# 32 unused bytes ahead of a two-block transformer kernel's SBUF tiles: where the operands of its matmuls stand modulo 64 bytes

## The chip, the cores and the metric

The kernel runs on one core of a Trainium2 chip. The metric is device time in microseconds (us), median of several executions of the same program. TensorE (PE) multiplies, VectorE (DVE), ScalarE (ACT) and GpSimd (POOL) do the rest, SyncE (SP) issues most of the transfers.

## The reference

1,024 tokens of width 1,024, float32, pass through two blocks of two layers each. Cut to what matters here:

```python
for l in range(2):                     # first block
    h = rms_norm(x, pre_norm_g[l])
    aq, ak, av, ag, bq, bk, bv, bg = split(h @ w_in[l])          # 3,328 columns
    oa = diff_attention(...)           # 4 heads, bias, softmax(c=0) - lam * softmax(c=1)
    ob = gqa_attention(...)            # 8 query heads on 2 key heads
    x = x + rms_norm(concat(ya, yb) @ w_out[l], post_norm_g[l])
for l in range(2):                     # second block
    u, v, z_a, q, k, val, z_b, q_idx, k_idx, w_idx = split(modulated(layer_norm(x)) @ w_in_2[l])
    score = sum_h w_idx * relu(q_idx @ k_idx.T)                  # top 256 keys of each query
    y_b = silu(z_b) * attention over the chosen keys
    x = layer_norm(ALPHA * x + gate * (concat(y_a, y_b) @ w_out_2[l]))
```

## The kernel before

Every large product is made of three matmuls of a reduced float32 type: each factor is split into a high half and the rest (`hh` and `hl` for the rows, `w_hi` and `w_lo` for the weights, and so on), and high x high, high x low, low x high are added in PSUM. One matmul has a stationary operand of 128x128, loaded into the array, and a moving operand of 128x512 (in some groups 128x256) that streams past it. The trace names a matmul `ps<-moving,stationary`: `ps<-w_hi,hl` moves weights past rows.

The stages of one layer of the first block: the input projection (line L751, seven groups of columns, eight chunks of 128 features each; each chunk is 24 matmuls, eight PSUM banks by three terms), the differential attention with the grouped one beginning in its shadow (lines L1448 to L1502 and L1100 to L1145), and the closing phase (`multiply` at L1855: output weights past the rows of one token tile, 48 matmuls for a tile; then norms, transposes L1870, and the first matmuls of the next layer, L1885). The second block: index projection (L2157), index scores (L2655), the projection of the rest beside the search for the 256th largest score (L2516 on PE, the search on DVE, L2341 to L2426), attention (L1100 to L1145), closing phase (L1855).

Chunks of weights go round a ring of four. Two of the four slots are tiles that outlive a layer (`w_early`, and `w_first` with their two halves), the other two are `w_raw`, `w_hi` and `w_lo` of the phase. So L751 and L2157 alternate: two chunks (48 matmuls) from `w_first`, two chunks from `w_hi` and `w_lo`. In L2516 and L1855 all weights come from the phase's own tiles.

Where the tiles stand. `hh`, `hl`, `w_early`, `w_first` and `o_raw` are allocated from the right end of SBUF, everything else from the left, each at the next multiple of 32 bytes:

```python
    hh = c.enter_context(nc.sbuf_tensor(unique("hh"), [P, K, S], F32R, side="right"))
    halves = c.enter_context(nc.sbuf_tensor(unique("w_first"), [P, 2, EARLY, BANK], F32R, side="right"))
```

Offsets in bytes within a partition, as the built program has them; every slice that a matmul reads begins a multiple of 512 bytes behind its tile's start:

| tiles | offset before | modulo 64 before | modulo 64 after |
|---|---|---|---|
| hh, hl (rows, split) | 196576, 163808 | 32 | 32 |
| w_early, w_first (weights, right) | 159712, 151520 | 32 | 32 |
| w_hi, w_lo of L751 | 105536, 109632 | 0 | 32 |
| w_hi, w_lo of L2157 | 138368, 142464 | 0 | 32 |
| w_hi, w_lo of L2516 | 115840, 121984 | 0 | 32 |
| o_w_hi, o_w_lo of L1855 | 85056, 117824 | 0 | 32 |
| a_rows, a_values, a_attn_t_*, a_prob, b_*, x_*, ident | for one, 203840 | 0 | 32 |
| i_queries (moved past: w_first) | 23616 | 0 | 32 |

Call a matmul **matched** when its moving operand and the stationary operand loaded while it runs stand alike modulo 64, and **mixed** when they don't. Before, `w_first` with `hh` or `hl` is matched (32 and 32), attention is matched (0 and 0), and `w_hi`, `w_lo`, `o_w_hi`, `o_w_lo` with `hh` or `hl` are mixed.

Of the kernel before, what the change touches and what calls it, by code (L numbers as in the profile page):

```python
# [26 lines left out]
P = 128  # L27
# [24 lines left out]
def unique(name):  # L52

    _named[name] = _named.get(name, 0) + 1
    return name if _named[name] == 1 else f"{name}_{_named[name]}"
# [75 lines left out]
def clear_stale(nc):  # L131
    with nc.Block() as block:
        @block.sync
        def _(sp):
            for s in Phase.stale:
                sp.sem_clear(s)
    for s in Phase.stale:
        nc.release_semaphore(s)
    Phase.stale = []
# [54 lines left out]
def build(nc, a, out):  # L194

    with ExitStack() as ctx:
        def sb(name, shape, dt=F32, c=ctx):
            return c.enter_context(nc.sbuf_tensor(unique(name), shape, dt))

        ps = ctx.enter_context(nc.psum_tensor("ps", [P, 8, BANK], F32))  # L200
        ident = sb("ident", [P, P])
        ones_mean = sb("ones_mean", [P, P])
        nhalf = sb("nhalf", [P, 1])
        env = dict(ps=ps, ident=ident, ones_mean=ones_mean, nhalf=nhalf, sb=sb,
                   xcur=nc.dram_tensor("xcur", [S, D], F32, kind="Internal").ap(),
                   bias_rows=nc.dram_tensor("bias_rows", [A_HEADS, 2 * S], F32, kind="Internal"),
                   bias_tiles=nc.dram_tensor("bias_tiles", [A_HEADS * P, 2 * S - P], F32, kind="Internal").ap(),
                   gates=nc.dram_tensor("gates", [2, 8, P, BANK], F32, kind="Internal").ap(),
                   ada_sums=nc.dram_tensor("ada_sums", [DEPTH, P, 3 * D], F32, kind="Internal").ap(),
                   gate_rows=nc.dram_tensor("gate_rows", [DEPTH, P, D], F32, kind="Internal").ap(),  # L210
                   mod_cols=sb("mod_cols", [P, DEPTH, 2, K]), ones=sb("ones", [P, P]),
                   b_ada_cols=sb("b_ada_cols", [P, DEPTH, 2, K]), cond=sb("cond", [P, K]), g_cols=sb("g_cols", [P, DEPTH, K]), neg_lam=sb("neg_lam", [P, DEPTH]),
                   g_sub=sb("g_sub", [P, DEPTH]), qk_gain=sb("qk_gain", [P, DEPTH, 2, HD]),
                   rope2=sb("rope2", [P, T, 2, HD]),
                   bias_ready=nc.alloc_semaphore("bias_ready"))
        first = ctx.enter_context(ExitStack())
        env["cos_sin"] = sb("cos_sin_t", [P, T, 2, HD], c=first)
        hs = ExitStack()
        hh, hl = both_halves(nc, hs)
        early = early_chunks(nc, a, hs, "w_in", 0, 2048)  # L220
        opening_phase(nc, a, env, a["x"], env["g_cols"][:, 0, :], hh, hl, early)
        for l in range(DEPTH):
            hs, hh, hl, early = first_layer(nc, a, env, l, hs, hh, hl, early, a["x"] if l == 0 else env["xcur"],
                                            env["xcur"])
        first.close()
        for l in range(DEPTH):
            hs, hh, hl, early = second_layer(nc, a, env, l, hs, hh, hl, early, out if l == DEPTH - 1 else env["xcur"])
        hs.close()
        clear_stale(nc)
# [1703 lines left out]
def both_halves(nc, c):  # L1933
    hh = c.enter_context(nc.sbuf_tensor(unique("hh"), [P, K, S], F32R, side="right"))
    hl = c.enter_context(nc.sbuf_tensor(unique("hl"), [P, K, S], F32R, side="right"))
    return hh, hl


def early_chunks(nc, a, c, name, l, c0):

    tile = c.enter_context(nc.sbuf_tensor(unique("w_early"), [P, EARLY, BANK], F32, side="right"))
    halves = c.enter_context(nc.sbuf_tensor(unique("w_first"), [P, 2, EARLY, BANK], F32R, side="right"))
    return Early(nc, tile, lambda ch: a[name][l, ch * P:(ch + 1) * P, c0:c0 + BANK], halves)
# [821 lines left out]
```

## Time and profile before

| what | value |
|---|---|
| median of 3 runs (lowest, highest) | 3019.06 us (3018.59, 3022.52) |
| span of the profiled execution | 3016.2 us |
| time around the span, by the median | 2.9 us |
| TensorE's mean granted clock | 0.953 of full |
| PE busy | 2663.9 us, 88% |
| DVE, ACT, POOL busy | 67%, 52%, 38% |

The span runs from the first to the last instruction; the profiled execution has no time of its own beside it, and the difference to the median is what lies around the span. Matmuls overlap in the pipeline, so the duration of one in the profile (some 400 ns) is not what it costs: the distance from its start to the start of the next one is. A matmul stream's cost is therefore read here as the length of a stretch divided by the number of matmuls that begin in it.

### The profile page before, as it was taken

The page shows a single profiled execution, that of the slowest core. Times are in us where ns is not written, and L with a number is a line of the kernel's source. Part 1 is how long each engine was busy: PE and PEld are TensorE (multiplying, and loading weights), DVE is VectorE, ACT ScalarE, POOL GpSimd, SP SyncE. Part 2 cuts the span into 40 slices and gives each one's busy share as a digit, 9 for nine tenths or more (in the row PEclk, how much of TensorE's full clock was granted, in tenths as well). Part 3 has the DMA queues.
Part 4 walks back from the last instruction along what each step waited for, and adds up shares of the span by engine and source line. Part 5 has one row for each costly group of instructions (what it writes and reads, how often), then busy time and mean ns, then how long its engine had stood idle before and what let it go on. Part 6 is the DMA issues. An engine that isn't in the chain of part 4 may idle for free. (4 is left out here: it accounts for less than half of the span.)

```text
span 3016.2 us, 41560 instructions
## 1 busy us (share of the span) xinstructions
PE 2663.9 (88%) x14032; PEld 2088.5 (69%) x14032; DVE 2026.1 (67%) x4312; ACT 1563.8 (52%) x3035; POOL 1160.5 (38%) x987
## 2 busy tenths in 40 slices
PE   6999888899999997979999897997889897997887
PEld 5877665677878775656777685776667685776666
DVE  4472487798544724867884358997767349997766
ACT  4221366788432114757872317684864317674851
POOL 0100177665101003865641002983842003983841
PEclk9999999999999998989999999997999899997999
DMA  4443210100424421001013101110032101110022
GB/s 127 118 141 103 96 41 8 43 1 21 140 70 146 129 79 57 21 8 43 1 60 136 51 20 31 44 46 25 1 122 81 62 22 25 46 43 25 2 91 84
DMA packets 90751, 181.94 MB, mean 60 GB/s; under 512 B 12552, under 2 KB 27912, under 8 KB 90504
## 3 DMA queue, kind: packets, MB, share of 16 engines
q1 hardware_dynamic: 74124, 150.69, 15.7%
q10 hardware_dynamic: 16416, 28.61, 3.3%
q8 instruction: 111, 1.82, 0.3%
q14 instruction: 100, 0.82, 0.1%
HBM read 149.87 MB, written 33.33 MB: 61 GB/s over the span
## 5 line engine op out<-in xcount | busy, mean ns | idle before, releaser
L1397 POOL TENSOR_SCALAR a_prob<-a_prob,a_ratio 128x1024 f32<-128x1024 f32 x64 | 71.9, 1123 | 510.0 <-DVE a_ratio L1356 510.0
L2341 DVE TENSOR_SCALAR_CACHE_REDUCE select_rows<-masks,select_cuts 128x1024 bf16<-128x1024 int16 (+7 forms) x264 | 228.9, 870 | 0.2
L1855 PE MATMUL ps<-o_w_hi,hh 128*128 128x512 f32 x512 | 211.2, 413 | 9.6 <-DVE o_w_lo L1775 9.6
L1855 PE MATMUL ps<-o_w_lo,hh 128*128 128x512 f32 x512 | 206.5, 403 | 0.0
L1855 PE MATMUL ps<-o_w_hi,hl 128*128 128x512 f32 x512 | 205.8, 402 | 0.0
L751 PE MATMUL ps<-w_first,hh 128*128 128x512 f32 (+1 forms) x616 | 178.5, 376 | 19.4 <-DVE w_first L632 4.9
L1831 POOL TENSOR_TENSOR o_rstd<-o_rstd,nhalf 128x1 f32<-128x1 f32 x56 | 46.7, 834 | 385.2 <-DVE o_rstd L1712 226.4
L1068 POOL TENSOR_SCALAR b_prob<-b_prob,a_guest_small 128x1024 f32<-128x1024 f32 x128 | 144.1, 1126 | 128.0 <-DVE a_guest_small L1012 125.3
L1345 DVE CUSTOM_DVE_ANT_0 a_prob<-ps,a_bias 128x1024 f32<-128x1024 f32 x128 | 151.7, 1221 | 61.7 <-PE ps L1487 57.1
L1004 DVE CUSTOM_DVE_ANT_1 b_prob<-ps,a_guest_small 128x1024 f32<-128x1024 f32 x128 | 156.0, 1219 | 31.2 <-PE ps L1145 31.2
L987 DVE TENSOR_TENSOR a_attn_t_lo<-ps,a_attn_t_hi 128x512 fp32r<-128x512 f32 x256 | 163.7, 680 | 14.2 <-ACT a_attn_t_hi L934 13.7
L2516 PE MATMUL ps<-hh,w_hi 128*128 128x512 f32 x384 | 153.0, 398 | 13.8 <-POOL w_lo L2479 6.8
L940 ACT ACTIVATE b_prob<-b_prob,a_guest_small 128x1024 f32<-128x1024 f32 x128 | 147.6, 1153 | 30.5 <-DVE a_guest_small L1004 30.1
L934 ACT ACTIVATE a_attn_t_hi<-ps 128x512 fp32r<-128x512 f32 x256 | 139.3, 598 | 35.8 <-PE ps L1106 34.9
L1400 POOL TENSOR_TENSOR a_prob<-a_prob 128x1024 f32<-128x1024 f32 x64 | 152.7, 2386 | 5.3
L1300 ACT ACTIVATE a_prob<-a_prob,a_neg_max 128x1024 f32<-128x1024 f32 x128 | 146.0, 1148 | 16.5 <-DVE a_neg_max L1345 16.2
L2516 PE MATMUL ps<-hh,w_lo 128*128 128x512 f32 x384 | 152.5, 397 | 0.0
L2516 PE MATMUL ps<-hl,w_hi 128*128 128x512 f32 x384 | 152.3, 397 | 0.0
L567 ACT ACTIVATE w_hi<-w_raw 128x512 fp32r<-128x512 f32 (+1 forms) x54 | 32.4, 600 | 227.8 <-PE ps L751 223.4
L751 PEld LDWEIGHTS ps<-w_first,hh 128*128 128x128 f32 x616 | 112.3, 192 | 44.8 <-issue 10.0
L567 ACT ACTIVATE w_first<-w_early 128x512 fp32r<-128x512 f32 (+1 forms) x54 | 32.3, 600 | 213.0 <-PE ps L751 202.8
L1106 PE MATMUL ps<-ident,b_prob 128*128 128x128 f32 x1024 | 139.3, 277 | 3.1 <-DVE b_key_stack L979 1.9
(380 smaller groups left out, 8111.5 us busy)
## 6 DMA issues: line engine op xcount, KB each, us to landing
w_early<-in_w_in SPq DMA_DIRECT2D x108, 256.0 KB, 2.8
ada_w<-in_w_ada ACTq DMA_DIRECT2D x96, 256.0 KB, 2.7
w_raw<-in_w_in SPq DMA_DIRECT2D x78, 256.0 KB, 2.8
ak<-gates SPq DMA_DIRECT2D x32, 256.0 KB, 3.7
xcur<-aq SPq DMA_DIRECT2D x16, 512.0 KB, 4.6
y<-xcur SPq DMA_DIRECT2D x16, 512.0 KB, 3.7
a_bias<-bias_tiles SPq DMA_DIRECT2D x8, 960.0 KB, 4.9
bq<-in_w_out SPq DMA_DIRECT2D x12, 512.0 KB, 3.8
```

Source lines behind the costliest of these rows:

```text
L751: mm = nc.tensor.matmul(o, lhs, rhs, start=(k == 0 and i == 0), stop=(k == K - 1 and i == 2))
L934: nc.scalar.activation(ath[:, kk % SLOTS, lo:], ps[:, bank(e), lo:], ACT.Copy).then_inc(th_done, 1)
L940: nc.scalar.activation(prob(g), prob(g), ACT.Exp, bias=nm[:, g % NS:g % NS + 1], scale=-1.0, accum_out=sums[:, g % NS:g % NS + 1]).then_in ...
L987: nc.vector.tensor_tensor(atl[:, kk % SLOTS, lo:], ps[:, bank(e), lo:], ath[:, kk % SLOTS, lo:].bitcast(F32), ALU.subtract).then_inc(tl_do ...
L1004: nc.vector.tensor_tensor_reduce(out=row_view(prob(g), g), in0=score_view(g), in1=added, scale=-1.0, scalar=3.0e38, op0=ALU.add, op1=ALU.m ...
L1068: nc.gpsimd.tensor_scalar(prob(b), prob(b), rr[:, b % NS:b % NS + 1], 0.5, ALU.mult, ALU.mult).then_inc(normed, 1)
L1300: nc.scalar.activation(row, row, ACT.Exp, bias=nm[:, g % NS, m:m + 1], scale=-1.0, accum_out=out).then_inc(exped, 1)
L1345: nc.vector.tensor_tensor_reduce(out=row, in0=scores_of(g, m), in1=bias, scale=-1.0, scalar=3.0e38, op0=ALU.add, op1=ALU.min, accum_out=nm ...
L1400: nc.gpsimd.tensor_tensor(row0(g), row0(g), row1(g), ALU.add).then_inc(combined, 1)
L1855: mm = nc.tensor.matmul(o, lhs, rhs, start=(k == 0 and i == 0), stop=(k == K - 1 and i == 2))
L2341: spare_free[z] = mark(nc.vector.tensor_scalar(spare[:, z, 0:(qb + 1) * P], values, against, None, op, ALU.add, accum_out=column(count_of, ...
L2516: mm = nc.tensor.matmul(ps[:, b, :], lhs, rhs, start=(k == 0 and i == 0), stop=(k == K - 1 and i == 2))
```

## The change

One tile of 128 partitions by 8 float32 values, 32 bytes, that nothing reads or writes, is allocated ahead of all tiles of the left side. Each of them moves up by 32 bytes; the tiles of the right side stay. The built program has the same 26,593 instructions in the same order on every engine; only addresses differ.

```diff
         ps = ctx.enter_context(nc.psum_tensor("ps", [P, 8, BANK], F32))
+        sb("left_edge", [P, 8])
         ident = sb("ident", [P, P])
         ones_mean = sb("ones_mean", [P, P])
```

## Rows read from the trace of the kernel before

**Rows 1.** The page: busy us, share of the span, instructions.

```profile
PE 2663.9 (88%) x14032; PEld 2088.5 (69%) x14032; DVE 2026.1 (67%) x4312; ACT 1563.8 (52%) x3035; POOL 1160.5 (38%) x987
```

**Rows 2.** Stages: stretch, us, busy us by engine, granted clock, DMA share, GB/s.

```profile
41.78:348.50 306.72, 296.03 (x1344) 242.90 (x1344) 127.56 (x241) 58.11 (x107) 13.54 (x1) 0.98 0.38 115
...
740.00:863.50 123.50, 115.09 (x530) 92.30 (x529) 64.95 (x96) 65.79 (x110) 17.32 (x22) 0.99 0.30 107
...
1700.00:1807.00 107.00, 104.50 (x538) 88.27 (x536) 41.53 (x84) 16.41 (x37) 0.00 (x0) 0.99 0.15 40
...
1864.30:2056.10 191.80, 182.03 (x768) 143.28 (x768) 189.36 (x574) 128.83 (x334) 167.31 (x126) 1.00 0.18 47
```

**Rows 3.** PE in order of time around a change of ring slots in L751.

```profile
1134.46 0.40 PE L751 MATMUL ps<-w_hi,hl 128*128 128x512 f32 x1
1134.70 0.63 PE L751 MATMUL ps<-w_first,hh 128*128 128x512 f32 x2
```

**Rows 4.** PE alone in stretches of one kind of matmul: stretch, us, busy (xcount), clock, DMA.

```profile
1123.49:1134.70 11.21, 11.21 (x49) 1.00 0.00 0
1134.70:1145.62 10.92, 10.92 (x49) 1.00 0.00 0
1749.26:1760.50 11.24, 11.24 (x49) 1.00 0.10 23
1760.50:1771.43 10.93, 10.93 (x50) 1.00 0.12 26
753.64:796.58 42.94, 42.94 (x185) 1.00 0.46 164
...
1675.56:1679.24 3.68, 3.68 (x17) 1.00 0.00 0
1795.59:1801.34 5.75, 5.75 (x51) 1.00 0.00 0
1789.95:1795.59 5.64, 5.64 (x51) 1.00 0.01 3
...
95.92:101.67 5.75, 5.75 (x50) 1.00 0.65 180
```

**Rows 5.** PE groups by shape: count, busy, mean ns of one, idle before.

```profile
L1855 PE MATMUL ps<-o_w_hi,hh 128*128 128x512 f32 x512 | 211.2, 413 | 9.6 <-DVE o_w_lo L1775 9.6
L2516 PE MATMUL ps<-hh,w_hi 128*128 128x512 f32 x384 | 153.0, 398 | 13.8 <-POOL w_lo L2479 6.8 <-ACT y L2265 4.3 <-ACT q L2265 2.7
L1106 PE MATMUL ps<-ident,b_prob 128*128 128x128 f32 x1024 | 139.3, 277 | 3.1 <-DVE b_key_stack L979 1.9 <-DVE a_attn_t_lo L987 0.7 <-DVE b_query_stack L979 0.4
L1487 PE MATMUL ps<-a_rows 64*128 64x512 f32 x768 | 115.0, 435 | 21.9 <-DVE a_neg_max L1345 18.2 <-DVE a_rows L1323 2.8
L1145 PE MATMUL ps<-b_key_stack,b_query_stack 64*128 64x512 f32 x768 | 107.5, 411 | 11.3 <-DVE a_guest_small L1004 10.4
L751 PE MATMUL ps<-w_hi,hl 128*128 128x512 f32 x256 | 102.0, 399 | 0.0
L751 PE MATMUL ps<-hl,w_hi 128*128 128x512 f32 x128 | 50.7, 396 | 0.0
L2157 PE MATMUL ps<-w_hi,hl 128*128 128x512 f32 x128 | 50.7, 396 | 0.0
```

**Rows 6.** DVE near the end of L2516's stage, in order of time.

```profile
2044.41 1.47 DVE L2424 SCALAR_TENSOR_TENSOR select_rows<-select_rows,select_counts,masks 128x384 f32<-128x384 f32 x1
2060.19 0.89 DVE L2424 SCALAR_TENSOR_TENSOR v_rows<-v_rows,select_counts,masks 128x640 f32<-128x640 f32 x1
```

**Rows 7.** Splitting a weight chunk on DVE, slots at 32 and at 0.

```profile
L632 DVE TENSOR_TENSOR w_lo<-w_raw,w_hi 128x512 fp32r<-128x512 f32 x46 | 31.8, 692 | 133.4 <-ACT w_hi L567 133.4
L632 DVE TENSOR_TENSOR w_first<-w_early,w_first 128x512 fp32r<-128x512 f32 x46 | 31.8, 692 | 121.3 <-ACT w_first L567 121.3
```

**Rows 8.** A burst of attention products, PE in order of time.

```profile
700.93 0.39 PE L1123 MATMUL ps<-a_attn_t_hi,b_values 128*128 128x512 f32 x1
701.16 0.40 PE L1124 MATMUL ps<-a_attn_t_lo,b_values 128*128 128x512 f32 x1
```

## The prediction

> **What bounds the kernel now.** I read the page first: PE is busy 88% of the span, the next engine 67% [rows 1]. A busy share says nothing about single stages, so I cut the span into stages [rows 2]: PE is busy 296.0 of 306.7 us in the first input projection, 115.1 of 123.5 in a closing phase, 104.5 of 107.0 in the index projection. There a shorter matmul shortens the kernel. In L2516's stage DVE is busy 189.4 of 191.8 us and PE 182.0: there DVE's search ends last. Attention, the rest of the time, is matched before and after.
>
> The question is then whether the distance between two matmuls hangs on where their operands stand. The kernel itself holds the comparison, since its ring alternates between slots at 32 and at 0 modulo 64. I took from the order of time the instants at which L751 passes from one kind of slot to the other; one such border is shown, at 1134.70 [rows 3]. Between borders there are two chunks, 2 x 24 = 48 matmuls that begin (the view counts one or more that were still running too). All at the granted clock of 1.00, the 2.4 GHz level, without one idle moment [rows 4]:
> - L751, mixed (w_hi, w_lo past hh, hl): 11.21 us, 233.5 ns each; matched (w_first past hh, hl): 10.92 us, 227.5 ns each.
> - L2157, mixed: 11.24 us, 234.2 ns; matched: 10.93 us, 227.7 ns.
> - L1855, mixed, 184 in a row: 42.94 us, 233.4 ns.
>
> So the same shapes from the same instruction differ by 6.0 ns (11.21 - 10.92 = 0.29 us over 48) and 6.5 ns (0.31 over 48). L2157's mixed tiles stand at 138,368 and the matched ones at 151,520, so it is hardly the end of SBUF that counts. It is either the place modulo 64 or a coarser relation (below).
>
> **The change part by part.**
> - *The new tile.* No instruction touches it; cost nothing.
> - *L751.* Mixed matmuls of 512 columns become matched: w_hi and w_lo give three groups of 256 in the form that moves weights and three of 128 in the form that moves rows [rows 5] (one of each is shown), 1,152 in all. 1,152 x 6.0 ns = 7.0 us.
> - *L2157.* Three groups of 128 [rows 5]: 384 x 6.5 ns = 2.5 us.
> - *L1855.* Three groups of 512 [rows 5]: 1,536 x (233.4 - 227.5) = 9.1 us. But in three of the four closing phases the stream is broken by transposes, and a short matched run is dearer: L1885, 16 matched matmuls in 3.68 us, 230 ns each [rows 4]. About 24 restarts of ten matmuls or so at 2.5 ns and what the transposes break on top: I take off 1 us. 8.1 us.
> - *Groups of 256 columns.* Here matched is no gain: in L2157 5.75 us for 48 matched against 5.64 mixed, in L751's mixed ones it would save nothing either, 5.75 [rows 4]. 192 matmuls in L2157 by 2.3 ns: a loss of 0.4 us.
> - *L2516.* Three groups of 384 and three of 128 [rows 5] (one is shown), 1,536 matmuls by about 6 ns are 9.2 us on PE, but DVE ends last there [rows 2]. The cover is DVE's search; with that gone the gain would be all 9.2. A second-hand gain: DVE's last operations run beside POOL's splitting, one of 384 elements takes 1.47 us then, and one of 640 elements takes 0.89 us when POOL has stopped [rows 6]. POOL is paced by PE late in the stage, so its last split comes earlier, by up to 3 us of the stage's PE gain of 4.6 a layer (some is lost where PE waits for POOL early on). Half of that at most reaches DVE in each of two layers. Between 0 and 3 us, I take 1.
> - *Attention, transposes, index scores.* Moving and stationary operands move together and stay matched (L2655 goes from mixed to matched, in pairs of 64 rows that wait for ACT). Cost nothing by the relation; both ends below.
> - *DVE, ACT, POOL, DMA.* A weight chunk's split takes 692 ns on DVE with all operands at 32 and 692 ns with all at 0 [rows 7]. Nothing.
>
> Sum: 7.0 + 2.5 + 8.1 - 0.4 + 1.0 = 18.2 us. The profiled span of 3016.2 becomes 2998.0; with the 2.9 us around it that the median shows, 3001 us. A difference of 0.2%, 6 us, is about what a measurement of this kernel can tell from no change.
>
> Here the Trainium skill speaks against the change. Its page "SBUF — State Buffer", section "Who interferes with whom", gives TensorE two independent read ports, one for the moving operand and one for the weight load, and says that PE never waits on anyone; by that rule addresses would not matter, and the time would be 3019. The rows do not agree: 11.21 against 10.92 us for the same 48 matmuls.
>
> **The rivals.**
> 1. *The relation is coarser than 64 bytes, so nothing or little is gained.* hh and w_first stand a multiple of 4,096 bytes apart; after the change hh and o_w_hi (85,088) are 111,488 apart, which is a multiple of 128 but not of 256. hh and w_hi of L2157 (138,400) are 58,176 apart, a multiple of 64 but not of 128. If 128 counts, L2157's 2.5 us stay away: 3003 to 3004. If 256 or more counts, all stay away: 3019. For it: the mixed groups of 256 columns are not alike, 5.64 us in L2157 and 5.75 in L751 [rows 4], and their tiles stand differently modulo 128. Against: at 512 columns both mixed places cost nearly the same, 234.2 and 233.5. The page's rule ends at the same 3019.
> 2. *Slower: 32 itself is a bad place for short bursts.* No row has a transpose, a pair of 64-row score matmuls or a short product with both operands at 32 in attention. Place: the attention stages. The three largest groups alone, L1106, L1487 and L1145, hold 1,024 + 768 + 768 = 2,560 such matmuls [rows 5], of 14,032 in all [rows 1]; of the others I put 1,600 beside them, an estimate. If each of the 4,160 paid the step of 6.0 ns and all lay on the path, that is 25 us: 3001 + 25 = 3026. It decides above 18.2 / 4,160 = 4.4 ns each. Against it: short matched runs at 32 in L1885 take 230 ns [rows 4], and at 0 in attention the distance is 0.23 us [rows 8].
> 3. *Faster still: 32 is a good place whatever the other operand does.* The same 4,160 matmuls gain; half of them lie under waits for DVE. At 3 ns, the most I would grant, 6 us more: 2995. The same two rows speak against it.
> 4. *L2516's gain gets through after all*, because POOL's and DVE's contention shrinks more than I take: 3 instead of 1 us, 2999. It belongs to the forecast's own spread.
>
> **How the numbers follow.** Forecast, with rival 1's milder half and rival 4: 0.73, own range 2996 to 3008 (the L1855 term halved by restarts gives 3005, the index term gone 3003). No gain (rival 1's other half, or the page's rule): 0.17, 3015 to 3023. Slower: 0.07. Faster still: 0.03. The likeliest alone holds less than 8 in 10, so the range reaches over the case of no gain: 2994 to 3021. Faster by over 0.2%: 0.75; within: 0.18; slower: 0.07.
>
> **What would show it.** In the profile after: L751's stretches of 48 from w_hi take 10.9 us like those from w_first; L1855's 184 in a row take 41.9 us instead of 42.94; L2157's 10.9 instead of 11.24 (if 11.2, the grain is 128); L2516's stream is faster, and yet its stage no shorter than by a microsecond. Attention's stages keep their length. Wrong it would be if the mixed kind's 233 ns stay, or if attention's stages grow.

## The result, and the profile after

| | before | after |
|---|---|---|
| median | 3019.34 us (20 runs, 3011.03 to 3022.80) | 3010.57 us (20 runs, 3005.32 to 3022.32) |
| span of the profiled execution | 3016.2 us | 3007.9 us |
| mean granted clock in it | 0.953 | 0.956 |

Ratio 0.9974, 95% interval 0.9967 to 0.9982: the kernel is faster by 0.26%, some 9 us. The forecast was 18.2 us. 3010.6 lies between the forecast's own range (2996 to 3008) and that of no gain (3015 to 3023). In the changed kernel every line behind the new tile is one higher: L752, L1856, L2158, L2517.

The page of the changed kernel, as in [rows 1]:

```profile
PE 2650.3 (88%) x14032; PEld 2083.9 (69%) x14032; DVE 2025.9 (67%) x4312; ACT 1563.1 (52%) x3035; POOL 1160.4 (39%) x987
```

Only PE's busy time has moved, by 13.6 us; DVE, ACT and POOL work as long as before, as forecast. Its stages, with the columns and in the order of [rows 2], each from the same matmul to the same matmul as there (within one), and the second differential attention as a third line:

```profile
42.33:348.20 305.87, 295.18 (x1344) 242.62 (x1344) 127.60 (x241) 58.47 (x107) 13.54 (x1) 0.98 0.37 116
739.47:862.68 123.21, 114.70 (x531) 92.66 (x530) 64.97 (x96) 65.82 (x111) 17.32 (x22) 0.98 0.31 107
1158.90:1559.31 400.41, 352.24 (x2176) 261.48 (x2177) 322.45 (x637) 299.69 (x535) 251.59 (x207) 0.95 0.08 24
1695.98:1802.31 106.33, 103.83 (x537) 87.73 (x536) 41.44 (x84) 16.26 (x36) 0.00 (x0) 0.99 0.15 40
1859.64:2050.28 190.64, 179.98 (x768) 142.81 (x768) 188.20 (x573) 128.64 (x334) 167.76 (x126) 1.00 0.18 48
```

The attention stage of the kernel before, for the third:

```profile
1158.81:1563.04 404.23, 355.77 (x2176) 263.97 (x2177) 322.01 (x637) 300.01 (x535) 251.78 (x207) 0.94 0.07 24
```

The stages that were to gain most gain least: 306.7 to 305.9 us in the projection, 123.5 to 123.2 in a closing phase. The largest single difference, 3.8 us, is in an attention stage, where I expected none. Its granted clock is 0.95 instead of 0.94.

Now the stretches of [rows 4], PE alone, same columns. The first two are the last ring slots of L752 in the second layer (w_hi and w_lo, then w_first), then L2158 likewise, L2158's w_hi and w_lo in the group of 256 columns, and 185 matmuls of L1856 in a row:

```profile
1123.64:1134.84 11.20, 11.20 (x50) 1.00 0.00 0
1134.84:1145.73 10.89, 10.89 (x49) 1.00 0.00 0
1745.19:1756.39 11.20, 11.20 (x49) 1.00 0.10 23
1756.39:1767.30 10.91, 10.91 (x50) 1.00 0.12 26
1785.77:1791.23 5.46, 5.46 (x51) 1.00 0.01 3
753.16:796.15 42.99, 42.99 (x186) 1.00 0.46 163
```

This is the failure in one view. Everything is alike modulo 64 now, and L752 still needs 11.20 us for 48 matmuls from w_hi and w_lo beside 10.89 from w_first; L2158 11.20 beside 10.91; L1856 42.99 / 185 = 232.4 ns each. The prediction named 10.9, 10.9 and 41.9 for 184. The border at 1134.84, in order of time, is the one of [rows 3]:

```profile
1134.61 0.39 PE L752 MATMUL ps<-w_hi,hl 128*128 128x512 f32 x1
1134.84 0.63 PE L752 MATMUL ps<-w_first,hh 128*128 128x512 f32 x2
```

### The profile page after: what moved, and what is told of

It reads as the page before. It is cut to its first block and busy times, and to the rows that moved or that the text cites. A ratio compares the mean times of both kernels' runs of the same rounds, so it can differ in the third digit from the quotient of the medians.

```text
span 3007.9 us, 41560 instructions
## 1 busy us (share of the span) xinstructions
PE 2650.3 (88%) x14032; PEld 2083.9 (69%) x14032; DVE 2025.9 (67%) x4312; ACT 1563.1 (52%) x3035; POOL 1160.4 (39%) x987
## 5 line engine op out<-in xcount | busy, mean ns | idle before, releaser
L1856 PE MATMUL ps<-o_w_hi,hh 128*128 128x512 f32 x512 | 211.0, 412 | 9.7 <-DVE o_w_lo L1776 9.6
L1856 PE MATMUL ps<-o_w_lo,hh 128*128 128x512 f32 x512 | 206.3, 403 | 0.0
L1856 PE MATMUL ps<-o_w_hi,hl 128*128 128x512 f32 x512 | 206.1, 403 | 0.0
L752 PE MATMUL ps<-w_first,hh 128*128 128x512 f32 (+1 forms) x616 | 180.4, 379 | 19.5 <-DVE w_first L633 4.8
L2517 PE MATMUL ps<-hh,w_hi 128*128 128x512 f32 x384 | 152.4, 397 | 15.1 <-ACT y L2266 8.0
L2517 PE MATMUL ps<-hh,w_lo 128*128 128x512 f32 x384 | 151.3, 394 | 0.0
L2517 PE MATMUL ps<-hl,w_hi 128*128 128x512 f32 x384 | 150.6, 392 | 0.0
L752 PEld LDWEIGHTS ps<-w_first,hh 128*128 128x128 f32 x616 | 113.9, 194 | 44.8 <-issue 10.0
L633 DVE TENSOR_TENSOR w_lo<-w_raw,w_hi 128x512 fp32r<-128x512 f32 (+1 forms) x54 | 35.2, 653 | 158.8 <-ACT w_hi L568 158.1
```

Of the source, the lines that this page charges most:

```text
L752: mm = nc.tensor.matmul(o, lhs, rhs, start=(k == 0 and i == 0), stop=(k == K - 1 and i == 2))
L1856: mm = nc.tensor.matmul(o, lhs, rhs, start=(k == 0 and i == 0), stop=(k == K - 1 and i == 2))
L2517: mm = nc.tensor.matmul(ps[:, b, :], lhs, rhs, start=(k == 0 and i == 0), stop=(k == K - 1 and i == 2))
```

## The experiments

All medians below stand beside runs of the kernel before that were made on the same chip in turn with them. In what follows, **distance** is the offset of the stationary operand that is loaded next minus that of the moving operand, modulo 256. Before, it is 160 for L751's and L1855's weights moving past rows, 96 for L2157's and L2516's, 0 for w_first; a slot with rows moving past weights has the negative of it.

### Which distance counts

Four kernels, each with one unused tile of another size or in another place:

```diff
+        sb("left_edge", [P, 40])
         ident = sb("ident", [P, P])
```

That is left160; in left416 the tile has 104 values, in left352 88. right32 has it in both_halves instead, so that w_early and w_first move down and the left side stays:

```diff
     hl = c.enter_context(nc.sbuf_tensor(unique("hl"), [P, K, S], F32R, side="right"))
+    c.enter_context(nc.sbuf_tensor(unique("right_gap"), [P, 8], F32, side="right"))
```

**left160.** 

> The left edge is 160 bytes: L751's and L1855's weight tiles stand 256 modulo 512 from hh, L2157's and L2516's 192. If a grain of 256 bytes is enough, L751 and L1855 go to 227.5 ns; by theory A (grain 512) they stay at 230 to 234. By rival B nothing changes either, 3010 us.

**left416.** 

> The left edge is 416 bytes instead of 32; nothing else changes. The profile of the change showed that standing alike modulo 64 took the weight streams only from 233.5 to about 232.5 ns, not to 227.5. Theory A, the relation between moving and stationary operand counts at a grain of 512 bytes (w_first and hh stand a multiple of 512 apart): here w_hi, w_lo of L751 and o_w_hi, o_w_lo of L1855 also stand a multiple of 512 bytes from hh, so their streams go to 227.5 ns; 48 of L751 take 10.92 us, a long row of L1855 227.5 ns each; L2157 and L2516 (448 off) stay near 233. Time 15 us or so below before. Rival B, the region of SBUF counts (both operands high up): L751 and L1855 stay at 232 to 234 ns, time near 3010. Rival C, the grain is coarser than 512: as B.

**left352.** 

> The left edge is 352 bytes: L2157's and L2516's weight tiles stand a multiple of 512 bytes from hh, L751's and L1855's 64 off. Theory A: L2157's and L2516's streams go to 227.5 ns, L751's and L1855's stay at 231 to 234; since L2516's stage ends with DVE, the time is only 3 to 5 us below the change's with the same granted clock. Rival B: no stream changes.

**right32.** 

> No left edge; instead 32 unused bytes between hl and w_early on the right side, so w_early and w_first stand 32 bytes off hh and hl, still at the same end of SBUF. Theory A: the streams from w_first lose their 227.5 ns and run at 232 to 234 like the others; the projections get longer by about 6 ns x 1,400 matmuls, 8 us, time near 3027. Rival B (region): w_first's streams keep 227.5 ns and the time stays at 3019.

| kernel | distance in L751, L1855 | in L2157 | of w_first | median us | before us | ratio |
|---|---|---|---|---|---|---|
| left160 | 0 | 192 | 0 | 2995.57 | 3018.81 | 0.9915 (0.9899 to 0.9932) |
| left416 | 0 | 192 | 0 | 2995.20 | 3018.81 | 0.9915 (0.9900 to 0.9930) |
| left352 | 64 | 0 | 0 | 3014.36 | 3018.81 | 0.9981 (0.9971 to 0.9991) |
| right32 | 160 | 96 | 32 | 3024.53 | 3018.81 | 1.0011 (1.0001 to 1.0022) |

PE alone in left160: 48 matmuls from w_hi and w_lo in L752, the 48 from w_first behind them, and 167 in a row in L1856:

```profile
52.54:63.42 10.88, 10.88 (x50) 1.00 0.25 72
63.42:74.30 10.88, 10.88 (x50) 1.00 0.25 74
750.65:788.55 37.90, 37.90 (x168) 1.00 0.48 167
```

Here the two kinds of slot are equal, and L1856 takes 37.90 / 167 = 226.9 ns. The kernel gains 23 us, more than the forecast for the 32 bytes and more than the 15 us or so expected of left416. left352 has the good distance in L2158 (second line) and not in L752 (first):

```profile
52.17:63.37 11.20, 11.20 (x50) 1.00 0.24 70
1698.95:1709.85 10.90, 10.90 (x49) 1.00 0.58 170
```

Its streams are as expected of the relation, and its time isn't: 3014.4 us, where 3 to 5 us below the changed kernel's 3010.6 were expected at an equal clock. Its nine runs have a mean granted clock of 0.9497, the lowest of all kernels here; that goes with 3.5 us by the correlation worked out below, and the rest of the miss stays open.

right32 takes it from w_first, which stays at the same end of SBUF. First w_hi and w_lo, then w_first:

```profile
53.81:65.02 11.21, 11.21 (x49) 1.00 0.22 70
65.02:76.21 11.19, 11.19 (x49) 1.00 0.25 72
```

10.92 us has become 11.19. So w_first was not quick for its place or its history, but for its distance, and the theory of a good region of SBUF falls. left160 and left416 differ by 256 bytes and give the same time and the same streams: the distance counts modulo 256 (left160 alone rules out 512).

### Whose gain are the 9 us

The streams that I can add up in the changed kernel explain 3.6 us (below), and the largest difference was in attention. Two kernels divide the change: weights32 moves only the weight tiles and what stands behind them in their phases, rest32 moves everything else by 32 and the weights by 256, which leaves their distance as it was. The changed kernel ran again beside them, with all256, which brings every product of rows and weights to distance 0.

weights32, in the three phases with w_raw or o_w_hi (one is shown) and in second_layer for L2516's tiles:

```diff
+        sb("w_gap", [P, 8])
         wh = sb("o_w_hi", [P, K, D], F32R)
...
-            ring_at = -(-nc.sbuf_base // 32) * 32
+            ring_at = -(-nc.sbuf_base // 32) * 32 + 32
```

rest32 has the change's left_edge, a w_gap of 56 values (224 bytes) in the same places, and ring_at + 224. all256 has left_edge and the two tiles of statistics ahead of ident, and second_layer takes these:

```diff
+        sb("left_edge", [P, 24])
+        v_stats = [sb("v_mean", [P, T]), sb("v_var", [P, T])]
-        v_mean = sb("v_mean", [P, T], c=late)
-        v_var = sb("v_var", [P, T], c=late)
+        v_mean, v_var = env["v_stats"]
```

**after_again.** 

> The changed kernel once more, beside the two that divide it. Its time was 3010.6 against 3019.3 us. The streams that I can add up in its trace give 2.7 us (L751 1.0, L1855 1.4, L2157 0.3); the other 6 are either spread over the attention stages as less time at the lower clock, or the streams' gain by another route. Expected: 3008 to 3013.

**weights32.** 

> Only the weight tiles (w_raw, w_hi, w_lo of L751 and L2157, those of L2516, o_w_hi and o_w_lo) and what stands behind them in their phases move by 32 bytes; attention keeps its places of before. Theory A (the gain is the streams', 2.7 us, and the clock's change in attention belongs to the places of attention's own tiles): 3016. Theory B (the gain is all bought in the projections and closing phases, what the attention stages show follows from them): the same as the changed kernel, 3009 to 3013.

**rest32.** 

> The complement: everything on the left moves by 32 bytes, the weight tiles by 256, so that the streams stand to the rows as before modulo 256, and attention's tiles stand as in the changed kernel. Streams of L751, L1855 and L2157 at 233.4 to 234.2 ns as before. Theory A: 3013, some 6 us less than before. Theory B: 3019. If both halves gave nothing, the 8 us would be scatter between batches of runs.

**all256.** 

> 160 bytes at the left edge, 64 of them v_mean and v_var, which become permanent tiles, so that o_w_hi, w_hi of L751, w_hi of L2157 and w_hi of L2516 all stand a multiple of 256 bytes from the rows. Grain 256: L2157 from 234.2 to 227 ns as well, 384 x 7 = 2.7 us off the 2995.6 us of the kernel with 160 bytes; L2516's stream 227 ns, with DVE ending its stage: 2991 to 2994. The theory that only certain pairs of tiles are good and the rest luck: 2995 or more.

| kernel | median us | before us | ratio |
|---|---|---|---|
| after_again | 3011.59 | 3019.61 | 0.9978 (0.9969 to 0.9987) |
| weights32 | 3008.56 | 3019.61 | 0.9965 (0.9951 to 0.9978) |
| rest32 | 3019.22 | 3019.61 | 0.9990 (0.9980 to 1.0000) |
| all256 | 2993.72 | 3019.61 | 0.9918 (0.9905 to 0.9932) |

Theory A, that attention's own tiles bring the part that the streams don't, falls: with attention's tiles where they were, weights32 has the whole gain, and rest32, with attention's tiles moved, has next to none of it. PE alone in weights32 (L752, L1857) with the second differential attention as the third line:

```profile
53.05:64.25 11.20, 11.20 (x50) 1.00 0.24 70
754.62:793.43 38.81, 38.81 (x169) 1.00 0.47 163
1156.06:1556.14 400.08, 349.54 (x2177) 0.96 0.07 24
```

The same three in rest32 (L753 and L1858 there):

```profile
54.14:65.36 11.22, 11.22 (x50) 1.00 0.24 70
757.27:796.25 38.98, 38.98 (x169) 1.00 0.46 162
1158.26:1562.39 404.13, 355.71 (x2177) 0.94 0.07 24
```

The attention stage takes 400.1 us in weights32 at a granted clock of 0.96, and 404.1 in rest32 at 0.94, which is to 0.1 us the 404.23 of the kernel before. Its instructions are the same in both; its tiles stand where they stood before in weights32, and 32 bytes higher in rest32. With the medians above, that speaks against the places of attention's tiles. It does not show that the streams ahead decide it: each line is one execution, and left160 and ends64 (below), whose streams and distances are the same, differ here nearly as much. Their second differential attention, left160 first:

```profile
1149.20:1549.30 400.10, 352.20 (x2177) 0.95 0.07 24
1152.25:1555.67 403.42, 355.18 (x2176) 0.94 0.08 24
```

In all256, L753 and L1857, and L2159's first stretch from w_hi and w_lo as the third line:

```profile
54.42:65.30 10.88, 10.88 (x50) 1.00 0.24 72
752.58:790.46 37.88, 37.88 (x168) 1.00 0.49 167
1688.14:1699.04 10.90, 10.90 (x49) 1.00 0.55 170
```

Its time, 2993.7 us, is the shortest of all kernels here, 0.8% below before. It is 1.9 us below left160 by the medians, where the last step of L2157 to 227 ns was to give 2.7 us; the intervals of the two ratios overlap.

### Distance alone, and the operand that counts

left224 is left160 with 56 values, right128 is right32 with 32 values. ends64 has a right_gap of 16 values ahead of hh, so that everything on the right moves down, and a left_edge of 24. hl32 has two gaps around hl:

```diff
     hh = c.enter_context(nc.sbuf_tensor(unique("hh"), [P, K, S], F32R, side="right"))
+    c.enter_context(nc.sbuf_tensor(unique("right_gap"), [P, 8], F32, side="right"))
     hl = c.enter_context(nc.sbuf_tensor(unique("hl"), [P, K, S], F32R, side="right"))
+    c.enter_context(nc.sbuf_tensor(unique("right_gap"), [P, 56], F32, side="right"))
```

**left224.** 

> 224 bytes at the left edge: weight tiles of L751 and L1855 stand 192 modulo 256 from the rows, those of L2157 128. Grain 256 with the levels seen so far (192: 229.5 ns, 128: 232.4 to 233.2): L751 1,152 x 4.2 = 4.8 us, L1855 1,536 x 3.9 = 6.0, L2157 384 x 1 = 0.4, 11 us in all: 3008 at an unchanged clock, 3004 to 3010. The theory that only the exact multiple of 256 is better, and 229.5 belonged to L2516's stage alone: 3019.

**right128.** 

> Weights of the right side 128 bytes lower, all else as before: w_first stands 128 modulo 256 from the rows, w_hi and o_w_hi as before. If the distance modulo 256 decides: w_first's streams 232.4 to 233.2 instead of 227.4 ns, 1,536 x 5.4 = 8.3 us slower, 3027; clock as in the kernel with 32 bytes there (which was at 3024.5), perhaps 4 less: 3023 to 3028. If w_first is quick for its place or its history (it outlives the layer): 3019 and 227.4 ns, which the 32-byte gap already makes unlikely.

**ends64.** 

> Everything on the right 64 bytes lower and everything on the left 96 bytes higher: the distances between rows and weights are those of the kernel with 160 bytes at the left edge modulo 256 (0 for L751 and L1855, 192 for L2157 and L2516), but no tile stands where it stood there. If only distances count: 2995 to 2997 and the same stream times, 227 ns and 229.5. If the place itself counts: any of the other levels, up to 3019.

**hl32.** 

> hl stands 32 bytes lower than before against hh, w_first keeps its distance of 0 modulo 256 from hh. So in the streams of w_first past hh, hh, hl the stationary operand that is in the array and the one that is being loaded for the next matmul differ in place. If the one being loaded counts (the moving operand and the next weights are read at the same time): 233 ns only for the matmul with hh in the array and hl next, 227 for the two others. If the one in the array counts: 233 only for the matmul with hl in the array. Time about 3022.

| kernel | median us | before us | ratio |
|---|---|---|---|
| left224 | 3008.68 | 3018.94 | 0.9966 (0.9956 to 0.9976) |
| right128 | 3016.29 | 3018.94 | 0.9993 (0.9983 to 1.0003) |
| ends64 | 2996.71 | 3018.94 | 0.9930 (0.9915 to 0.9944) |
| hl32 | 3021.76 (one run) | 3018.94 | |

ends64, L752 from w_hi and w_lo, then w_first, then L2159 from w_hi and w_lo:

```profile
52.44:63.32 10.88, 10.88 (x49) 1.00 0.24 72
63.32:74.20 10.88, 10.88 (x49) 1.00 0.23 74
1692.86:1703.85 10.99, 10.99 (x50) 1.00 0.55 169
```

No tile of rows or weights stands where it stood in left160, the distances are the same, and so are the streams and the time, to 1.1 us. Only the distance counts, not the place. left224, L752 and L1856 at distance 192:

```profile
52.56:63.56 11.00, 11.00 (x50) 1.00 0.25 72
757.82:796.06 38.24, 38.24 (x169) 1.00 0.50 165
```

11.00 / 48 = 229.2 ns and 38.24 / 167 = 229.0, a middle level as expected, and 10.3 us gained. right128, w_hi and w_lo as before, then w_first at 128:

```profile
52.49:63.70 11.21, 11.21 (x49) 1.00 0.23 70
63.70:74.86 11.16, 11.16 (x50) 1.00 0.24 72
```

The stream is as expected, 11.16 / 48 = 232.5 ns, and the time isn't: 3016.3, where I expected 3023 to 3028. Its ten runs show mean granted clocks from 0.955 to 0.961, those of before in the same hours 0.952 on average. The streams lose 8 us; the higher clock goes with some 9 us less by the correlation worked out below.

hl32 separates the operand in the array from the one that is being loaded. Mean start-to-start times of L751's matmuls of w_first, from all of them at the full clock:

```
moving    in the array   loaded next   ns      count
w_first   hh (0)         hh (0)        228.0   225
w_first   hh (0)         hl (224)      234.2   236
w_first   hl (224)       hh (0)        231.9   237
```

The dearest is the one during which hl is loaded, for the operand that is being loaded; but the next one isn't free of it either, and in L2159 the same three take 231.6, 231.5 and 232.6 ns. Neither theory's picture comes out clean. A delay in one matmul seems to be handed on to the next; which read waits for which stays open.

### The levels

All streams of the kernels but hl32 with the clock at full, 128x512 unless said otherwise, in runs of several dozen or more, by distance modulo 256:

```
distance    0      32     64     96     128    160    192    224
512 col.    226.7  233.2  233.2  234.1  232.4  233.3  228.9  233.3
       to   228.0         233.3  234.3  233.2  233.6  229.8
256 col.    119.6  118.3  113.7  117.3  118.5  119.8  117.9
       to   120.0                117.4  118.8  120.0
```

Each level with a range comes from two or more kernels, or from other lines of one; those of 0 and 128 come from both ends of SBUF as well. In L2517 of the changed kernel, which is broken more often, the stretches at distance 192 average 230.2 ns. The kernel before has 160 and 96, the changed one 128 and 64.

## Why the prediction was wrong

**The step that failed** is "it is either the place modulo 64 or a coarser relation", decided for modulo 64, and so the prices of 6.0, 6.5 and 5.9 ns for a mixed matmul that becomes matched. The observation under it was right: the two kinds of slot do differ by 6 ns in the kernel before, for where they stand. But two slots cannot tell modulo 64 from modulo 256, and I took the finest grain that fitted. The term by term reading, with the levels in the changed kernel's trace (my sums over all dense matmuls at full clock):

| term | forecast us | measured us |
|---|---|---|
| L751, 512 columns | 7.0 (1,152 x 6.0 ns is 6.9) | 1.0 (768 x 0.4 ns, 384 x 1.7) |
| L2157, 512 columns | 2.5 | 0.3 (384 x 0.9) |
| L1855 | 8.1 | 1.4 (1,536 x 0.9) |
| groups of 256 columns | -0.4 | +0.9 (192 x 3.7 in L2157, 192 x 1.2 in L751) |
| sum of these | 17.2 | 3.6 |

At the true grain the 17.2 us are there. left160 has its L751 from 233.6 to 226.7 and 234.1 to 226.7 ns, L1855 from 233.4 to 227.2, L2157 from 234.2 to 229.5: 768 x 6.9 + 384 x 7.4 + 1,536 x 6.2 + 384 x 4.7 = 19.5 us, and it gains 23.2.

**The rival that came nearest** is the first one in its second half, "if 256 or more counts, all stay away: 3019", at 0.17. Its arithmetic was complete: 111,488 is a multiple of 128 and not of 256. What spoke for it, the unlike groups of 256 columns in [rows 4] (5.64 and 5.75 us), I named and weighed too low; a relation modulo 64 cannot give two values for two mixed places, one modulo 128 or 256 can, and 5.46 in the changed kernel is a third. Against it I held that 234.2 and 233.5 are nearly the same. They are, as most distances but 0 and 192 are. Its price was wrong in its turn: the kernel is 9 us faster, not the same, since the new distances are slightly better (3.6 us); what else it gained follows.

**The clock.** The streams' 3.6 us and the microsecond or less that L2516's stage keeps (below) leave about 4 of the 9 by the medians. Within one kernel the time follows its mean granted clock: over all runs of all kernels, each kernel's about its own mean, it is 1.5 us less for each 0.001 more. That is a correlation; no run sets the clock by itself. The changed kernel's 31 runs have 0.9536 on average, the 56 of before 0.9520: 2.4 us. At an equal clock the changed kernel is 4.7 us faster by the means, a microsecond more than its streams give. The same working for the others:

| kernel | mean clock | difference of means us | of it clock | rest | streams by the levels |
|---|---|---|---|---|---|
| changed (31 runs) | 0.9536 | -7.1 | -2.4 | -4.7 | -3.6 |
| weights32 | 0.9550 | -10.7 | -4.6 | -6.1 | -3.6 |
| rest32 | 0.9522 | -2.3 | -0.3 | -2.0 | 0 |
| left160 | 0.9545 | -24.0 | -3.9 | -20.2 | -19.4 |
| left416 | 0.9540 | -24.2 | -3.1 | -21.1 | -19.5 |
| ends64 | 0.9533 | -22.2 | -2.0 | -20.2 | -19.4 |
| all256 | 0.9528 | -24.5 | -1.2 | -23.3 | -20.1 |
| left224 | 0.9511 | -10.8 | +1.3 | -12.1 | -11.1 |
| right32 | 0.9547 | +4.1 | -4.2 | +8.3 | +8.2 |
| right128 | 0.9581 | -2.8 | -9.2 | +6.4 | +7.7 |
| left352 | 0.9497 | -6.0 | +3.5 | -9.5 | -5.9 |

In eight of the eleven kernels the last two columns agree within 2 us, in all within 4. That the clock's part does not hang on where attention's tiles stand, weights32 and rest32 indicate by their means (0.9550 and 0.9522, before 0.9520). That it is set by the streams' timing is a guess. In the profiled executions the clock is at its lower level, 1.2 GHz, for 51.2 us of the second differential attention in before and rest32, 31.0 in weights32 and after_again, 41.0 in left160 and all256; but the changed kernel's first profile has 41.0 where after_again, the same kernel, has 31.0, and the stage takes 400.4 and 400.1 us, while ends64, with left160's streams, has 47.8. So single executions scatter as much as kernels differ, and what sets the clock there stays open.

**L2516.** The forecast's reading holds in its order: DVE still ends last, 188.2 of 190.6 us. PE's busy time in the first layer falls by 2.0 us (182.0 to 180.0), where the forecast had 4.6 a layer. The stage is 1.2 us shorter, where I had put 0.5 for a layer. From its first matmul to the next stage's it takes 192.1 us before, 191.0 in the changed kernel, 192.2 in left160, left416 and rest32, 191.3 in all256. The second-hand gain is there where L2516's own stream is faster: PE is busy 179.5 us in all256, but 181.2 in left160, where the rows that move past the weights stand at distance 64 and keep their 233.3 ns. From the changed kernel to all256 it doesn't grow. What follows it, the mix past the spatial weights, is 0.9 us longer in the changed kernel: most of the microsecond is given back.

**The other steps.** Attention's spacing stays at the full clock (from L1472's start to L1473's 229.8 and 229.5 ns), DVE's split of a chunk stays, the new tile costs nothing. Rival 2, a bad 32, is not seen: attention's tiles stand at 32 modulo 64 in the changed kernel, rest32, left160 and ends64, and in none is the rest of the table above left with a loss to explain. Rival 3, a good 32 worth 6 us, isn't seen either: rest32, whose tiles of attention stand at 32 and whose streams are those of before, is 2.0 us faster at an equal clock, and from the start of L1472 to that of L1473 it takes 229.3 ns there, 229.8 before. But weights32, with attention's tiles at 0, leaves 2.5 us unexplained too, so a small gain is neither shown nor excluded.

**The rule weighed against the change.** The rule in the Trainium skill, "SBUF — State Buffer", section "Who interferes with whom", that TensorE's two read ports are independent and that it never waits on anyone, would have every kernel here at before's 3019 us. all256 at 2993.7 beside 3019.6 and right32's 11.19 us for 48 matmuls that took 10.92 say otherwise. The stretches in place of that rule: 226.7 ns at distance 0, 233.3 at 64.

## What to carry to other kernels

Where a dense stream of matmuls bounds a stage, divide its stretches by the length of one matmul kind and compare the same shape between tiles; if two differ by 2 or 3%, work out the offset of the moving operand and of the weights loaded beside it modulo 256 bytes, and pad so that the difference is 0 (226.7 to 228.0 ns here for 512 columns, 233 to 234 at most other distances; with 256 columns, 64 was the better distance). Before a pad is priced, all the relations that fit the rows have to be listed, and the new offsets put through each: two observed places fit many moduli, and a pad of 32 bytes that mends the finest may leave the true one as it was. Of a change this small, look at the mean granted clock of many runs first: by the correlation above it goes with up to 9 us here.

## What had not been expected of the hardware

A distance of 192 is nearly as good as 0 (228.9 to 229.8 ns), and 64, its mirror image, is not (233.2). With 256 columns the order is another: 64 is the best, 113.7 ns, and 0 among the worst, 119.6 to 120.0; 48 of them took 5.46 us in the changed kernel, 5.75 at distance 0 [rows 4]. A right-hand gap of 128 bytes made the streams 8 us longer and the kernel no slower, while its mean granted clock rose from 0.952 to 0.958.
